# Pooling in a mixer: u kept turned, running sums on GpSimd, and two chunks' low parts cut in halves

### Which function is being tuned?

```python
proj = h @ w_in                       # h is 256 x 1024, w_in is 1024 x 2048
u = proj[..., 3 * D_ATTN:]            # 256 x 512, four groups of 128 channels
...
for g, w in enumerate((2, 4, 8, 16)):
    lo, hi = g * POOL_GROUP_DIM, (g + 1) * POOL_GROUP_DIM
    c = cs[:, :, lo:hi]               # cs: cumulative sum of u over the tokens
    start = jnp.maximum(t + 1 - w, 0)
    win_sum = c[:, 1:] - c[:, start]
    count = (t + 1 - start).astype(jnp.float32)
    outs.append(win_sum / count[None, :, None] - uf[:, :, lo:hi])
d = jnp.stack(outs, axis=2)
y = jnp.einsum('bsgc,gcd->bsgd', d, pool_w) # then a scale for each channel
...
return jnp.concatenate([a, p], axis=-1) @ w_out   # a: attention of 8 heads, p: the pooling
```

### What was edited?

The product for u now has weights as the stationary operand, so that a group comes out as channels x tokens: 96 matmuls of 256 columns instead of 48 of 512. A step of the loop does half of the depth of one group (four of the eight k), and the groups come in the order of windows 16, 8, 4, 2. A row of the tokens' scales is made by two transposes and a ScalarE copy. VectorE scales each group into a padded buffer, GpSimd adds shifted copies (4, 3, 2 and 1 additions) and corrects the first 16 tokens, and VectorE finishes with one operation. The band products and the two copies behind them are gone. The two low parts that GpSimd made are made by VectorE in four halves, between the heads.

```diff
-PA_BIAS, PA_BAND, PA_PW, PA_N = 0, 2048, 2048 + 1536, 4096
+PA_BIAS, PA_FIX, PA_PW, PA_LOADED, PA_N = 0, 2048, 2048 + 64, 2048 + 64 + 512, 4096
+WINDOWS = (2, 4, 8, 16)
+PAD = max(WINDOWS)
...
-        u_sb = view(work, 2048, 1024, "p (t c) -> p t c", t=NT)
+        u_pad = [view(work, 2048 + i * (PAD + S), PAD + S) for i in range(2)]
+        sum_pad = [view(work, 2048 + 2 * (PAD + S), PAD + S), view(work, 6912, PAD + S)]
+        mix_row = view(work, 6656, S)
...
+        fewer = view(par, PA_FIX, 64, "p (g s) -> p g s", g=4)
...
-            def u_step(k):
-
-                wh, wl = take(C_WIN + 6 + k // HALF)
-                for t in range(NT):
-                    w = slice((k % HALF) * BANK, (k % HALF + 1) * BANK)
-                    m = three(ps[:, 2 + t, :], xth[:, k, t * P:(t + 1) * P], xtl[:, k, t * P:(t + 1) * P], wh[:, w], wl[:, w], k == 0, k == KD - 1)
-                if k % HALF == HALF - 1:
-                    m.then_inc(chunk_used, 1)
+            def mixer_row():
+
+                pe.wait_ge(rstd_ready, 2)
+                for t in range(NT):
+                    m = pe.transpose(ps[:, 3, t * P:(t + 1) * P], rstd[:, t:t + 1].broadcast_to([P, P]), ident)
+                m.then_inc(row_psum, 1)
+
+            def u_step(step):
+
+                p, k0 = step // 2, step % 2 * HALF
+                wh, wl = take(C_WIN + 6 + p // 2)
+                if p == 1 and k0 == 0:
+                    pe.wait_ge(row_ready, 2)
+                if p >= 2 and k0 == 0:
+                    pe.wait_ge(u_turned, 4 + p - 1)
+                for k in range(k0, k0 + HALF):
+                    w = slice(k * S + p % 2 * P, k * S + p % 2 * P + P)
+                    m = three(ps[:, 2 + p % 2, 0:S], wh[:, w], wl[:, w], xth[:, k, :], xtl[:, k, :], k == 0, k == KD - 1)
+                if k0:
+                    m.then_inc(chunk_used if p % 2 else u_psum, 1)
...
+            mixer_row()
             u_step(0)
             scores1(0)
...
-                    pe.wait_ge(par_landed, 16)
-                    pe.wait_ge(u_ready, 2)
-                    for g in range(4):
-                        o = ps[:, 2 + g // 2, (g % 2) * S:(g % 2) * S + S]
-                        pe.matmul(o, u_sb[:, 0, g * P:(g + 1) * P], band[:, g, 0:S], start=True, stop=False)
-                        m = pe.matmul(o[:, P:S], u_sb[:, 1, g * P:(g + 1) * P], band[:, g, S:S + P], start=False, stop=True)
-                        if g % 2:
-                            m.then_inc(d_psum, 1)
...
+            pe.wait_ge(par_landed, 16)
+            pe.wait_ge(pooled, 4)
             for g in range(4):
-                pe.wait_ge(d_act if g // 2 else d_dve, 1)
                 m = pe.matmul(ps[:, 2 + g // 2, (g % 2) * S:(g % 2) * S + S], pool_w[:, g, :], d_t[:, g, :], start=True, stop=True)
...
+            row(1, 3, mix_row)
...
-                if h == 6:
-                    act.wait_ge(chunk_used, C_WIN + 8)
-                    act.activation(u_sb[:, 0, :], ps[:, 2, :], ACT.Copy, scale=rstd[:, 0:1]).then_inc(u_ready, 1)
...
-            act.wait_ge(d_psum, 2)
-            act.activation(d_t[:, 2:4, :].rearrange("p g s -> p (g s)"), ps[:, 3, :], ACT.Copy).then_inc(d_act, 1)
...
-            for c in [C_WOUT + 1, C_WOUT + 2] + list(range(C_FO, C_DQ)):
+            n_added = [0]
+
+            def in_order(i):
+
+                i.then_inc(pool_order, 1)
+                n_added[0] += 1
+                pool.wait_ge(pool_order, n_added[0])
+
+            for p in range(4):
+                g = 3 - p
+                pool.wait_ge(u_turned, 4 + p + 1)
+                if p:
+                    pool.wait_ge(pooled, p)
+                for j in range(4 - p):
+                    src = u_pad[p % 2] if j == 0 else sum_pad[(j - 1) % 2]
+                    back = 1 << j
+                    in_order(pool.tensor_tensor(sum_pad[j % 2][:, PAD:PAD + S], src[:, PAD:PAD + S], src[:, PAD - back:PAD + S - back], ALU.add))
+                first = sum_pad[(3 - p) % 2][:, PAD:2 * PAD]
+                pool.tensor_tensor(first, first, fewer[:, g, :], ALU.mult).then_inc(summed, 1)
+
+            for c in range(C_FO, C_DQ):
...
+            for pad in u_pad + sum_pad:
+                dve.memset(pad[:, 0:PAD], 0.0).then_inc(u_turned, 1)
+            dve.wait_ge(u_turned, 4)
...
+            def pool_begin(p):
+
+                if p % 2:
+                    dve.wait_ge(chunk_used, C_WIN + 7 + p // 2)
+                else:
+                    dve.wait_ge(u_psum, p // 2 + 1)
+                dve.wait_ge(row_ready, 2)
+                dve.tensor_tensor(u_pad[p % 2][:, PAD:PAD + S], ps[:, 2 + p % 2, 0:S], mix_row, ALU.mult).then_inc(u_turned, 1)
+
+            def pool_end(p):
+
+                g = 3 - p
+                dve.wait_ge(summed, p + 1)
+                dve.scalar_tensor_tensor(out=d_t[:, g, :], in0=sum_pad[(3 - p) % 2][:, PAD:PAD + S], scalar=1.0 / WINDOWS[g],
+                                         in1=u_pad[p % 2][:, PAD:PAD + S], op0=ALU.mult, op1=ALU.subtract).then_inc(pooled, 1)
+
+            def lo_half(c, half):
+
+                cols = slice(half * D, (half + 1) * D)
+                dve.wait_ge(hi_ready, c + 1)
+                i = dve.tensor_tensor(wlo[:, c % RING, cols], raw[:, c % RING, cols], whi[:, c % RING, cols].bitcast(F32), ALU.subtract)
+                if half:
+                    i.then_inc(lo_ready, 1)
+
             for h in range(H1):
                 masked(0, h, lambda t: bias1[:, h, P:2 * P] if t == 0 else bias1[:, h, :], SCORES1[h // 2])
-                if h == H1 - 1:
-                    dve.wait_ge(chunk_used, C_WIN + 8)
-                    dve.tensor_scalar(u_sb[:, 1, :], ps[:, 3, :], rstd[:, 1:2], None, ALU.mult).then_inc(u_ready, 1)
                 if h >= 1:
                     probs_out(0, h - 1, 6 + (h - 1) % 2)
                 if h % 2 == 0 and h >= 2:
                     rinv_of(h // 2 - 1)
                 if h in (4, 6):
                     divided(h // 2 - 2)
+                if h % 2 and h >= 3:
+                    pool_end(h // 2 - 1)
+                if h % 2:
+                    pool_begin(h // 2)
+                if h in (1, 2):
+                    lo_half(C_WOUT + 1, h - 1)
+                if h in (4, 5):
+                    lo_half(C_WOUT + 2, h - 4)
+            pool_end(3)
             outputs_lo(0)
             rinv_of(3)
-            dve.wait_ge(d_psum, 1)
-            dve.tensor_copy(d_t[:, 0:2, :].rearrange("p g s -> p (g s)"), ps[:, 2, :]).then_inc(d_dve, 1)
             probs_out(0, H1 - 1, 6 + (H1 - 1) % 2)
             divided(2)
             divided(3)
@@ -1728,7 +1787,6 @@
                 dve.wait_ge(p_hi, 2 * (g // 2) + 2)
                 dve.scalar_tensor_tensor(out=xtl[:, 4 + g, :], in0=ps[:, 2 + g // 2, (g % 2) * S:(g % 2) * S + S], scalar=sm[:, SM_PS + g:SM_PS + g + 1],
                                          in1=xth[:, 4 + g, :].bitcast(F32), op0=ALU.mult, op1=ALU.subtract).then_inc(p_lo, 1)
-            dve.wait_ge(lo_ready, C_WOUT + 3)
...
-    band = np.zeros((P, 4, S + P), np.float32)
-    for g, w in enumerate((2, 4, 8, 16)):
-        start = np.maximum(s + 1 - w, 0)
-        inside = (s[:, None] <= s[None, :]) & (s[:, None] >= start[None, :])
-        m = inside / (s + 1 - start)[None, :].astype(np.float32) - np.eye(S)
-        band[:, g, :S] = m[:P]
-        band[:, g, S:] = m[P:, P:]
+    fewer = np.array([[w / min(t + 1, w) for t in range(PAD)] for w in WINDOWS], np.float32).reshape(1, -1)
...
+    u_from = 3 * H1 * DH1
+    u_groups = i["w_in"][0][:, u_from:].reshape(D, 4, P)[:, ::-1]
+    a["win"] = np.concatenate([blocks(i["w_in"][0][:, :u_from], HALF, BANK), blocks(u_groups.reshape(D, 4 * P), KD, S)])
...
```

More of the change, by code:

```diff
@@ L177, in build @@
         bias1 = view(par, PA_BIAS, 2048, "p (h k) -> p h k", h=H1)
-        band = view(par, PA_BAND, 1536, "p (g s) -> p g s", g=4)
+        fewer = view(par, PA_FIX, 64, "p (g s) -> p g s", g=4)
         pool_w = view(par, PA_PW, 512, "p (g d) -> p g d", g=4)
@@ L252, in build @@
         qk_sq, qk_ss, qk_rms, qk_inv, qkn_ready = sem("qk_sq"), sem("qk_ss"), sem("qk_rms"), sem("qk_inv"), sem("qkn_ready")
-        u_ready, v1_ready = sem("u_ready"), sem("v1_ready")
-        d_psum, d_dve, d_act, y_psum, p_hi, p_lo = sem("d_psum"), sem("d_dve"), sem("d_act"), sem("y_psum"), sem("p_hi"), sem("p_lo")
+        v1_ready, u_psum, u_turned = sem("v1_ready"), sem("u_psum"), sem("u_turned")
+        pool_order, summed, pooled, y_psum, p_hi, p_lo = sem("pool_order"), sem("summed"), sem("pooled"), sem("y_psum"), sem("p_hi"), sem("p_lo")
         qk1_psum, q1_ready, k1_ready = sem("qk1_psum"), sem("q1_ready"), sem("k1_ready")
@@ L335, in _ @@
             sp.dma_start(cst[:, :], a["cst"]).then_inc(cst_landed, 16)
-            sp.dma_start(par[:, :], a["par1"]).then_inc(par_landed, 16)
+            sp.dma_start(par[:, 0:PA_LOADED], a["par1"]).then_inc(par_landed, 16)
             sp.dma_start(wf[:, :], a["wf"]).then_inc(wf_landed, 16)
@@ L491, in rstd_to_row @@
```

(29 more changed lines are left out.)

### Where does the old version spend its time?

The page is one execution under the profiler, slowest core; times in us unless marked ns, Lnnn a source line. Parts: engine busy times, 40 slices in busy tenths (PEclk is TensorE's granted clock), DMA queues, the critical chain, the costliest instruction groups (busy, mean ns, idle before and its releaser), DMA issues.

```text
span 709.7 us, 9738 instructions
## 1 busy us (share of the span) xinstructions
PE 699.4 (99%) x3732; PEld 595.6 (84%) x3732; DVE 480.4 (68%) x724; ACT 378.5 (53%) x517; POOL 55.6 (8%) x34
## 2 busy tenths in 40 slices
PE   8999999999999999999999999999999999999995
PEld 7888888888888788888888888888888888888884
DVE  5797777755576556777767855466764738889756
ACT  6864555444376655754445644477444534675450
POOL 0000000000000500000000000000005272130001
PEclk9999999999999999999999999999999999999998
DMA  8997555555446314655545556536574183544001
GB/s 282 378 333 284 187 206 191 178 182 204 148 176 239 120 52 157 243 205 203 178 177 185 201 212 235 177 122 235 181 250 157 38 319 118 179 141 156 1 1 59
DMA packets 21699, 129.33 MB, mean 182 GB/s; under 512 B 2584, under 2 KB 4512, under 8 KB 7456
## 3 DMA queue, kind: packets, MB, share of 16 engines
q1 hardware_dynamic: 19872, 126.85, 49.7%
q10 hardware_dynamic: 1632, 1.47, 0.6%
q0 software_dynamic: 160, 0.52, 0.2%
HBM read 127.79 MB, written 1.06 MB: 182 GB/s over the span
## 4 chain that ended last, share of the span: by engine, by line
PE 97%; DMA 2%; DVE 1%; ACT 0%; issue 0%; DVEq 0%
PE ps L429 24%; PE ps L394 16%; PE ps L396 16%; PE ps L395 16%; PE ps L435 13%; DMA work<-in_xt 2%; PE ps L414 1%; PE ps L643 1%; PE ps L995 1%; PE ps L814 1%; PE ps L448 1%; PE ps L418 1%; PE ps L574 1%; PE ps L698 1%; PE ps L700 1%; PE ps L699 1%
## 5 line engine op out<-in xcount | busy, mean ns | idle before, releaser
L1508 DVE TENSOR_TENSOR wlo<-raw,whi 128x2048 fp32r<-128x2048 f32 x69 | 159.1, 2314 | 40.1 <-ACT whi L1069 39.9
L429 PE MATMUL ps<-xt,whi 128*128 128x512 f32 x752 | 180.1, 391 | 0.0
L1069 ACT ACTIVATE whi<-raw 128x2048 fp32r<-128x2048 f32 x78 | 148.6, 1908 | 44.2 <-PE ps L396 42.1
L429 PEld LDWEIGHTS ps<-xt,whi 128*128 128x128 f32 x752 | 138.1, 188 | 26.7
L394 PE MATMUL ps<-whi,xt 128*128 128x512 f32 (+1 forms) x304 | 121.6, 400 | 0.1
L396 PE MATMUL ps<-whi,xt 128*128 128x512 f32 (+1 forms) x304 | 116.9, 385 | 0.0
L395 PE MATMUL ps<-wlo,xt 128*128 128x512 f32 (+1 forms) x304 | 116.7, 384 | 0.0
L435 PEld LDWEIGHTS ps<-xt,wlo 128*128 128x128 f32 x752 | 96.4, 191 | 3.7
L435 PE MATMUL ps<-xt,wlo 128*128 128x256 f32 x752 | 97.5, 283 | 0.0
L1461 POOL TENSOR_TENSOR wlo<-raw,whi 128x2048 fp32r<-128x2048 f32 (+1 forms) x9 | 41.0, 4558 | 547.5 <-ACT whi L1069 547.5
L1113 ACT ACTIVATE work<-ps 128x512 f32<-128x512 f32 x44 | 26.2, 597 | 95.4 <-PE ps L429 95.2
(11 more groups left out here) (236 smaller groups left out, 697.0 us busy)
## 6 DMA issues: line engine op xcount, KB each, us to landing
raw<-in_gu SPq DMA_DIRECT2D x41, 1024.0 KB, 4.8
raw<-in_dn SPq DMA_DIRECT2D x22, 1024.0 KB, 4.8
raw<-in_win SPq DMA_DIRECT2D x8, 1024.0 KB, 4.8
raw<-in_fqk SPq DMA_DIRECT2D x8, 1024.0 KB, 4.8
raw<-in_wout SPq DMA_DIRECT2D x4, 1024.0 KB, 5.6
raw<-in_fg SPq DMA_DIRECT2D x4, 1024.0 KB, 4.7
raw<-in_fv SPq DMA_DIRECT2D x4, 1024.0 KB, 4.7
raw<-in_fo SPq DMA_DIRECT2D x4, 1024.0 KB, 4.9
```

The lines of the kernel that those rows point to most:

```text
L429: return pe.matmul(ps[:, banks[u], :], wh[:, k * S + u * P:k * S + (u + 1) * P], x, start=k == 0, stop=k == KD - 1)
L1069: act.activation(whi[:, c % RING, 0:n], raw[:, c % RING, 0:n], ACT.Copy).then_inc(hi_ready, 1)
L1508: dve.tensor_tensor(wlo[:, c % RING, 0:n], raw[:, c % RING, 0:n], whi[:, c % RING, 0:n].bitcast(F32), ALU.subtract).then_inc(lo_ready, 1)
```

### How fast was the old version?

| what | value |
|---|---|
| median time | 711.62 us |
| profiled execution, its own time | 711.47 us |
| its span | 709.7 us |
| TensorE busy | 699.4 us (99%) |
| VectorE busy | 480.4 us (68%) |
| ScalarE busy | 378.5 us (53%) |
| GpSimd busy | 55.6 us (8%) |
| chain that ended last | TensorE 97% |
| granted clock of TensorE, 229 to 257 us | 1.00 |
| TensorE busy, 229 to 257 us | 28.00 us |
| VectorE busy, 229 to 257 us | 12.99 us |
| GpSimd busy, 229 to 257 us | 9.19 us |

### What was predicted before the run?

The prediction took TensorE to bound the kernel, without a wait between 229 and 257 us. It summed -2.1 us of work and about 3.4 of waits to 1.3 us more, 712.9 us, between 710.3 and 714.7.

### Faster or slower?

Slower: a run takes 0.70% more time than it did.

The changed kernel takes 716.72 us (median of six runs, 716.28 to 717.83) against 711.5 us before (also six runs by now); the ratio is 1.0070 with a 95% interval of 1.0059 to 1.0081. It is slower by about 5.2 us. The span of the profiled execution went from 709.7 to 715.1 us.

A forecast was written before the change was run, and what follows sets the result against it.

The forecast's parts named there:

- TensorE's own work shrinks by 2.1 us: On TensorE: band products save 2.7 us, against two transposes at about 0.25 and a dearer product for u.
- Two waits of 0.2 to 0.6 us between the heads, from the halves: Exponentials of heads 2 and 6 come 1.5 to 2 us later against 1.2 to 1.4 us of slack.
- The output product starts at 251.5 to 252.8 us: Behind the last head: the product, at 250.91 us before, waits for scaling, GpSimd's 1.2 to 1.4 us, finish and low part.
- Nothing behind the product's start waits longer: After the output product's start: no wait is longer than before, so the sum adds nothing for that stretch.
- What leaves TensorE's queue counts in full unless a new wait appears: Between 229 and 257 us, where TensorE never waits at granted clock 1.00: removed work shortens the time in full.

### Why was the prediction right about the direction and wrong about the size?

The kernel was forecast to become 1.3 us slower; it became 5.2 us slower. **The main cause of the loss is the order on VectorE behind the last head: the low part that the output product waits for was put behind the pooling's last operations and their wait for GpSimd.** With that one operation moved in front of them, the changed kernel took 712.83 us instead of 716.72. The forecast had this wait; what it mis-sized are the waits between the heads (0.8 us forecast, 2.4 measured), and what it left out is the clock behind the wait (1.6 us).

*TensorE's own work shrinks by 2.1 us.* This held. The band products are worth 2.72 us of TensorE's time, the row of scales cost 0.22 and the turned product 0.38, so that 2.12 are left. (The sum itself was slightly off: 48 matmuls at 0.23 us are 11.0 us and not 11.2, so by its own paces the turned product was 0.5 us dearer and not 0.3; the measured 0.38 lies between.) In the changed kernel with the halves cut to 16 columns and the low part first, the stage was 1.85 us shorter than before, and the kernel took 710.49 us, 0.9982 of the time before. The gain was there; it was spent on waits.

*Two waits of 0.2 to 0.6 us between the heads, from the halves.* Both came (0.24 and 0.29 us in the view of waits), but the dearest one was missed. The scores of the last pair of heads are written into the bank that head 5's score work reads, so TensorE waits for that work, and its slack there was 0.1 us: VectorE was done at 241.34 us and TensorE came at 241.46 in the kernel before.

```profile
241.26 0.08 DVE L1623 DVE_READ_ACCUMULATOR2_ANT st<- 128x1 f32 x1
...
241.46 0.93 PE L689 MATMUL ps<-work 64*128 64x128 f32 x8
```

A half of 1.2 us stands right ahead of it now. That wait was 1.22 us, and with the halves alone, on the kernel before, it was 1.0 us and the kernel took 713.04 us. I had looked for slack at the exponentials only, not at the reuse of a bank.

The two forecast waits make about 0.8 us; by growth of distances all waits between the heads came to 2.4 us. Cutting the halves to 16 columns gave back 1.8 us in the changed kernel, and 2.3 us (712.83 to 710.49) in the one with the low part first. This is the first of the two steps that failed.

*The output product starts at 251.5 to 252.8 us.* It started at 254.39 us, and it brought 0.39 of that along from ahead of the stage. The wait itself was forecast well: 3.4 us for all waits less 0.8 leave 2.6 for this one, and it came to 2.8. The chain was named in the right order (scaling, addition and correction, finish, low part), with 1.03 us of idle time for GpSimd in it. The start came later because the copy ahead of the chain waits for value products that the missed waits between the heads had pushed back, by 1.6 us more than forecast.

*Nothing behind the product's start waits longer.* True of waits, but the sum had no term for the clock, and this is the second step that failed. TensorE stood still for 2.5 us, the granted clock then read 0.50, and twelve matmuls took 4.47 us instead of 2.91. With ten discarded matmuls in the gap the clock stayed at 1.00, the twelve took 2.94 us, and the kernel took 715.3 us instead of 716.72. The Trainium skill says in "TensorE: Matmul & The Clock Gate", section "What's actually happening", that the gate has two states, 1.2 and 2.4 GHz; the trace agrees, with a granted clock of 0.50 and 1.00 and distances between starts of 0.43 and 0.23 us.

Put together: 2.1 of work less, 2.4 of waits between the heads, 2.8 at the output product and 1.6 of clock make 4.7 us in this stage, against a forecast of 2.1 of work less, 0.8 of waits between the heads and 2.6 at the output product.

*What leaves TensorE's queue counts in full unless a new wait appears.* Such a wait can stand hidden behind the work that leaves. In the kernel before, the band products also gave VectorE and ScalarE time for the last head: with these products cut to four of 16 columns, and nothing else changed, it took 710.57 us, 1.4 us less and not 2.7. In the changed kernel this gain is not lost: with the halves cut to 16 columns and the low part first, the stage was 1.85 us shorter than before. There the scaling of u, which took 0.69 us of ScalarE ahead of the last head's exponentials, is gone with the band, and these exponentials end 22.66 us behind the start of the stage instead of 23.18. That this makes the difference is argued from the order of the rows; no run put the scaling back.

### What carries over to other kernels?

When work is added to an engine with much idle time, the place decides and not the share: list, for every wait of the bounding engine behind the insertion, how long before it the awaited result was ready, the reuse of a bank or a buffer included. An operation that the bounding engine wants next goes ahead of every wait for a third engine; here that order alone was worth 4 us, clock included. And a wait of 2.5 us on TensorE may cost more than its length, because the work behind it can run at half clock.

### What did the runs show of the hardware?

GpSimd and VectorE hold each other up while both work on SBUF, and in these rows it is the one that starts second that loses time. From the timelines of GpSimd and VectorE, first in the changed kernel and then in the one with the halves cut to 16 columns and the low part first:

```profile
234.42 4.50 POOL L1487 TENSOR_TENSOR work<-work 128x256 f32<-128x256 f32 x4 [229.07 <-DVE work L1746]
236.42 1.22 DVE L1759 TENSOR_TENSOR wlo<-raw,whi 128x1024 fp32r<-128x1024 f32 x1
...
241.97 1.47 DVE L1759 TENSOR_TENSOR wlo<-raw,whi 128x1024 fp32r<-128x1024 f32 x1
242.44 1.08 POOL L1489 TENSOR_TENSOR work<-work,par 128x16 f32<-128x16 f32 x1
```

```profile
235.87 2.80 POOL L1487 TENSOR_TENSOR work<-work 128x256 f32<-128x256 f32 x4 [230.51 <-DVE work L1746]
...
243.01 0.41 DVE L1759 TENSOR_TENSOR wlo<-raw,whi 128x16 fp32r<-128x16 f32 x1
243.47 0.22 POOL L1489 TENSOR_TENSOR work<-work,par 128x16 f32<-128x16 f32 x1
```

Four additions took 4.50 us beside two halves of 1024 columns and 2.80 without them. The first of the four started 0.24 us behind the start of a half and took 1.45 us instead of 0.61, and a correction of 16 columns that started in the middle of a half took 1.08 us against 0.22. The halves themselves mostly lost nothing: three of the four took 1.21 to 1.22 us beside GpSimd's additions, as they did (1.19 to 1.22) in the kernel before with VectorE's halves alone, where GpSimd has nothing to do in this stretch. Only the half ahead of head 5 took 1.47 us. It started at 241.97 us, while an addition of GpSimd ran until 242.36. Cut to 16 columns, the operation in this place still took 0.41 us, against 0.15 to 0.17 in the three other places, and there too an addition was under way (until 243.39 us). So VectorE lost about 0.26 us at either length, which fits a wait for the end of one addition and not a slower pace. (The half at 236.42 us also began within an addition, but 0.14 us before its end, and lost nothing that shows.) The Trainium skill says in "SBUF — State Buffer", section "Who interferes with whom", that a VectorE instruction with two SBUF inputs contends with a GpSimd instruction that reads SBUF; the half is such an instruction, and the trace agrees, with 4.50 us against 2.80. Most of it lay off the path, since only the last group's 1.03 us was waited for, and no half ran then; the 0.26 us on the half ahead of head 5 were on it, though no run took them away alone.

The other surprise is that the clock behind a wait isn't fixed by the wait: it fell behind 2.52 us in one profiled run and held behind 2.75 us in another.
